# Row units beside the quarters of X and V instead of in bursts

**Profiler page.** One profiled execution on the slowest core, in us unless ns is written; L12 is line 12 of the kernel. 1 busy time (PEld: TensorE's weight loads), 2 busy tenths in 40 slices (PEclk: granted clock), 3 DMA queues, 4 the chain that ended last, 5 costly groups with the idle time before them and its releaser, 6 DMA issues.

```text
span 399.5 us, 11248 instructions; the slowest of 8 cores (385.9 to 399.5 us)
## 1 busy us (share of the span) xinstructions
PE 348.1 (87%) x5098; PEld 290.1 (73%) x5098; DVE 186.7 (47%) x375; ACT 122.9 (31%) x214; POOL 25.7 (6%) x44
## 2 busy tenths in 40 slices
PE   5999879988999669997599988999986899969792
PEld 5777768867888558887588876687976778658560
DVE  2683986290136902387022397768311082423243
ACT  3730655268423343255021156610000020000003
POOL 1031002021000000010000010000000010000000
PEclk9999889999999989999688888888888888889986
DMA  7999999656932792259843083469799999999801
GB/s 182 241 326 340 341 297 381 208 220 202 303 107 88 249 317 88 107 183 308 299 165 105 8 285 130 107 187 345 267 354 328 345 326 327 333 340 348 328 2 26
DMA packets 15983, 94.30 MB, mean 236 GB/s; under 512 B 2048, under 2 KB 2304, under 8 KB 5568
## 3 DMA queue, kind: packets, MB, share of 16 engines
q1 hardware_dynamic: 15936, 93.59, 69.6%
HBM read 93.32 MB, written 0.26 MB: 234 GB/s over the span
## 4 chain that ended last, share of the span: by engine, by line
PE 67%; issue 10%; DVE 9%; DMA 5%; SPq 4%; ACT 3%; POOLq 0%; POOL 0%; ACTq 0%; DVEq 0%
PE narrow L1010 29%; PE wide L987 8%; PE wide L988 8%; PE wide L989 8%; DMA raw<-units 5%; PE wide L1294 5%; DVE xs L661 4%; PE aux L1112 2%; SPq L322 1%; DVE wide L650 1%; PE aux L1127 1%; DVE wlo L602 1%; SPq L323 1%; PE aux L1073 1%; PE aux L1092 1%
## 5 line engine op out<-in xcount | busy, mean ns | idle before, releaser
L1010 PEld LDWEIGHTS narrow<-late,raw 128*64 128x64 f32 x1920 | 67.2, 152 | 18.9 <-issue 17.8
L1010 PE MATMUL narrow<-late,raw 128*64 128x66 f32 x1920 | 68.8, 238 | 13.7 <-issue 12.9
L602 DVE TENSOR_TENSOR wlo<-raw,whi 128x512 fp32r<-128x512 f32 x56 | 38.1, 688 | 85.4 <-ACT whi L425 85.4
L987 PE MATMUL wide<-t,whi 128*128 128x512 f32 x160 | 68.6, 429 | 4.0 <-DVE xs L661 2.0
L988 PE MATMUL wide<-t,whi 128*128 128x512 f32 x160 | 65.4, 409 | 0.0
L989 PE MATMUL wide<-t,wlo 128*128 128x512 f32 x160 | 65.1, 407 | 0.0
L425 ACT ACTIVATE whi<-raw 128x512 fp32r<-128x512 f32 x56 | 34.3, 627 | 84.9 <-PE wide L989 69.8
L1010 PE MATMUL narrow<-nwin,raw 128*64 128x66 f32 (+1 forms) x1408 | 47.5, 228 | 12.5 <-issue 12.5
L1010 PEld LDWEIGHTS narrow<-nwin,raw 128*64 128x64 f32 x1408 | 44.8, 142 | 17.3 <-issue 17.3
L987 PEld LDWEIGHTS wide<-t,whi 128*128 128x128 f32 x160 | 32.2, 201 | 12.8 <-issue 3.9
L661 DVE SCALAR_TENSOR_TENSOR xs<-wide,par,xs 128x511 f32<-128x511 f32 (+2 forms) x60 | 39.8, 736 | 0.0
(11 more groups left out here) (192 smaller groups left out, 345.8 us busy)
## 6 DMA issues: line engine op xcount, KB each, us to landing
raw<-units SPq DMA_DIRECT2D x81, 1024.0 KB, 8.9
raw<-units SPq DMA_DIRECT2D x8, 256.0 KB, 7.2
raw<-units SPq DMA_DIRECT2D x4, 512.0 KB, 13.7
seg<-x_cols SPq DMA_DIRECT2D x4, 256.0 KB, 7.8
xw<-x_cols SPq DMA_DIRECT2D x3, 256.0 KB, 6.8
v_bias<-biases SPq DMA_DIRECT2D x1, 512.0 KB, 27.7
xs<-spatial SPq DMA_DIRECT2D x1, 264.0 KB, 6.6
xs<-spatial_b SPq DMA_DIRECT2D x1, 264.0 KB, 7.3
```

Of the source, the lines that this page charges most:

```text
L602: V.tensor_tensor(low_unit(u)[:, part], loaded_unit(u)[:, part], high(q).bitcast(F32), ALU.subtract).then_inc(lo_ready, 1)
L987: MM(wide[:, f, :], high(q)[:, cut], th(k, 0, S), start=first, stop=False)
L1010: ins = MM(o[t * 64:(t + 1) * 64, f * n:(f + 1) * n], weights(u, kk, f * P + t * 64, f * P + (t + 1) * 64), rows(kk), start=first and kk = ...
```

**Starting point.**

| what | before |
|---|---|
| time, median of 3 runs | 401.17 us (398.45 to 407.32) |
| time of the profiled execution | 401.66 us |
| its span on the slowest core (core 0); the others | 399.5 us; 385.9 to 395.6 us |
| TensorE (matmul) busy | 348.1 us, 87% |
| VectorE, ScalarE, GpSimd busy | 186.7, 122.9, 25.7 us |
| moved by DMA | 94.30 MB, mean 236 GB/s |
| DMA share of 16 engines, 100 to 120 and 300 to 340 us | 0.60 and 0.97 |
| loading of one unit, 1024 KB, issue to landing | 8.9 us median |
| mean granted TensorE clock, core 0 and core 3 | 0.887 and 0.957 |

**Reference program.**

```python
n = rms_norm(h, norm1_w)
z, xbc, dt_raw, uv, gates = split(n @ w_in)
y_a = ssd_branch(z, xbc, dt_raw, ...)    # conv + silu on xbc, chunked scan, y * silu(z), rms_norm
y_b = sgu_branch(uv + uv_b, ...)         # gelu, layer_norm(v), u * (W_spatial v + b)
g_a, g_b = split(sigmoid(gates + b_gate))
h = h + (g_a * (y_a @ w_branch[:2048]) + g_b * (y_b @ w_branch[2048:])) @ w_out
n = rms_norm(h, norm2_w)
a_up, v_up = split(causal_dwconv(n @ w_up, conv_f_w, conv_f_b))
out = rms_norm(h + (silu(a_up) * v_up) @ w_down, final_norm_w)
```

**Modification.** The order of the units is changed so that one z unit (or, for X01, a u unit; for V1, two pa units) stands before each half of X and V, and TensorE takes a quarter of that row unit ahead of each quarter of the X or V unit. Branch A's four parts for each half of the channels are summed up in one PSUM bank instead of four times through VectorE into `pacc`; its gate is then multiplied in first, and the row factor `yrow` after. The four transposes of x (`place_rows`) come two in each of a group's X units instead of four in the second, and the scan follows inside the second unit. The instructions of ScalarE and VectorE are put in an order that goes with it.

```diff
-ORDER = ["B0", "B1", "C0", "C1", "z00", "z01", "X00", "X01", "u00", "u01", "u10", "u11", "z10", "z11", "X10", "X11",
-         "gb00", "gb01", "gb10", "gb11", "z20", "z21", "X20", "X21", "ga00", "ga01", "ga10", "ga11", "z30", "z31",
-         "pa00", "pa10", "X30", "X31", "pa01", "pa11", "V00", "V01", "V10", "V11", "pa02", "pa12", "pa03", "pa13",
+ORDER = ["B0", "B1", "C0", "C1", "z00", "z01", "X00", "u00", "X01", "u01", "u10", "u11", "z10", "X10", "z11", "X11",
+         "gb00", "gb01", "gb10", "gb11", "z20", "X20", "z21", "X21", "ga00", "ga01", "ga10", "ga11", "z30", "X30", "z31",
+         "X31", "pa00", "pa10", "pa01", "pa11", "V00", "V01", "pa02", "V10", "pa12", "V11", "pa03", "pa13",
...
-            def by_channels(n, between=lambda kk: None):
+            def by_channels(n, between=lambda kk: None, before=lambda kk: None):
 
                 u, half, group = U[SPLIT[n]], n % 2, n // 2
                 for kk in range(4):
+                    before(kk)
...
+            def beside(name, half):
+
+                return lambda kk: window_part(name, U[f"{name}{half}"], kk, half == 0, half == 1,
+                                              lambda kk: rows_of(4 * half + kk))
...
+            def branch_a_beside(c, q):
+
+                def part(kk):
+                    pe.wait_ge(ys_ready, q + 1)
+                    window_part(f"pa{c}", U[f"pa{c}{q}"], kk, q == 0, q == 3, lambda kk: ys[:, q % 3, kk, :])
+
+                return part
...
-            by_channels(2)
-            by_channels(3, b_rows)
+            by_channels(2, lambda kk: b_rows(kk - 2) if kk > 1 else None)
+            by_channels(3, lambda kk: b_rows(kk + 2) if kk < 2 else None, beside("u0", 0))
...
-            project("z1", 0)
-            project("z1", 1)
-            by_channels(4, at_second(decay_rows, 0))
-            by_channels(5, places(0))
-            project("gb0", 0)
-            scan(0)
-            project("gb0", 1)
-            project("gb1", 0)
-            project("gb1", 1)
-            project("z2", 0)
-            project("z2", 1)
...
+            by_channels(4, first_half(0), beside("z1", 0))
+            by_channels(5, second_half(0), beside("z1", 1))
+            for c in range(2):
+                project(f"gb{c}", 0)
+                project(f"gb{c}", 1)
+            by_channels(6, first_half(1), beside("z2", 0))
+            by_channels(7, second_half(1), beside("z2", 1))
...
-            v_unit(0, 0, at_second(decay_rows, 3))
-            v_unit(0, 1)
-            v_unit(1, 0, places(NG - 1))
-            scan(NG - 1)
+            v_unit(0, 0, lambda kk: decay_rows(NG - 1) if kk == 1 else None)
+            v_unit(0, 1, lambda kk: place_rows(NG - 1, kk))
+            v_unit(1, 0, lambda kk: scan(NG - 1) if kk == 2 else None, branch_a_beside(0, 2))
...
-            v_unit(1, 1)
-            branch_a(0, 2)
+            v_unit(1, 1, before=branch_a_beside(1, 2))
+            branch_a(0, 3)
             spatial_rows(0)
-            branch_a(1, 2)
             spatial_rows(1)
-            branch_a(0, 3)
+            branch_a(1, 3)
...
-            mix(0)
-            mix(1)
-            branch_a(1, 3)
...
             square_sums("ysq", sqacc, 4)
+            mix(0)
+            pe.wait_ge(y_diag_ready, 1)
+            row("yrow", y_diag)
+            mix(1)
```

On ScalarE and VectorE the same operations stand in another order; the parts that bear on the sum (`silus(NG, (0, 1))` are the first two of the last group's four):

```diff
             z_rows(0)
-            hi_to(13)
             act.wait_ge(dt_pre, 1)
             A(dex, du, ACT.Exp).then_inc(dt_exp, 1)
-            hi_to(14)
+            hi_to(13)
             act.wait_ge(dt_one, 1)
             A(dln, du, ACT.Ln).then_inc(dt_ln, 1)
-            hi_to(16)
+            hi_to(14)
             wait_taken(act, "C")
             A(cwin[:, :, :], cwin[:, :, :], ACT.Silu).then_inc(cwin_ready, 1)
...
-                silus(j + 1)
+                if j < NG - 1:
+                    silus(j + 1)
+                else:
+                    silus(NG, (0, 1))
+                    hi_to(8 * NG + 14)
+                    silus(NG, (2, 3))
+                    hi_to(8 * NG + 16)
...
-            def taps(n, tile):
+            def taps(n, tile, beside=0):
                 last = [None] * 4
                 for pair in ((0, 1), (2, 3)):
+                    if pair == (2, 3):
+                        lo_to(beside)
...
-                for t in range(NT):
-                    turned_x(j - 1, t)
-                    lo_to(8 * j + 17 + t)
+                lo_to(8 * j + 14)
+                turned_x(j - 1, 0)
+                lo_to(8 * j + 15)
+                turned_x(j - 1, 1)
+                lo_to(8 * j + 16)
+                turned_x(j - 1, 2)
+                lo_to(8 * j + 17)
+                turned_x(j - 1, 3)
+                lo_to(8 * j + 19)
                 norm_rows(j + 1, U[f"X{j}1"])
-                taps(j + 1, 4 * j)
+                taps(j + 1, 4 * j, 8 * j + 20)
```

More of the change, by code:

```diff
@@ L70 @@
 LOADS, HIGHS = 12, 4
-NARROW = ["C", "z0", "u0", "u1", "z1", "gb0", "gb1", "z2", "ga0", "ga1", "z3", "pa00", "pa10", "pa01", "pa11",
-          "pa02", "pa12", "pa03", "pa13", "pb0", "pb1", "wo0", "wo1"] + [f"up{i}" for i in range(FG)]
-ENDS = {g: U[g] if g.startswith("pa") else U[f"{g}:1"] if g.startswith("up") else U[f"{g}1"] for g in NARROW}
+NARROW = ["C", "z0", "u0", "u1", "z1", "gb0", "gb1", "z2", "ga0", "ga1", "z3", "pa0", "pa1",
+          "pb0", "pb1", "wo0", "wo1"] + [f"up{i}" for i in range(FG)]
+ENDS = {g: U[f"{g}3"] if g.startswith("pa") else U[f"{g}:1"] if g.startswith("up") else U[f"{g}1"] for g in NARROW}
 JOBS = ["dt", "dtt"] + [f"cb{t}" for t in range(NT)] + ["sums"] + [f"seg{c}" for c in range(8)]
@@ L80 @@
     JOBS += [f"e{_j}"] + [f"xt{_j}{t}" for t in range(NT)] + [f"off{_j}", f"yd{_j}"]
-JOBS += ["r0", "r1", "mix0", "mix1", "ysq", "yrow", "hsq", "hrow"]
+JOBS += ["r0", "r1", "ysq", "mix0", "yrow", "mix1", "hsq", "hrow"]
 J = {name: n for n, name in enumerate(JOBS)}
@@ L264, in build_program @@
         both_ready, vb_low, v_sum = sem("both_ready"), sem("vb_low"), sem("v_sum")
-        y_diag_ready, gates_scaled = sem("y_diag_ready"), sem("gates_scaled")
+        y_diag_ready = sem("y_diag_ready")
         m_done, h_done, n2_ready, h_sq = sem("m_done"), sem("h_done"), sem("n2_ready"), sem("h_sq")
@@ L336, in _ @@
                     sp_eng.dma_start(v_bias[:, :], bias_in.partition_broadcast(P)).then_inc(bias_in_place, 16)
-                if u == U["V10"] + LOADS:
+                if u == U["V01"] + LOADS:
                     wait_bank(sp_eng, f"xt{NG - 1}{PT}")
@@ L439, in first_taps, with silus @@
                       scale=col(C_CAW + 72 + tile + f)).then_inc(first_tap, 1)
-            def silus(n):
-                for f in range(4):
+            def silus(n, tiles=range(4)):
+                for f in tiles:
                     act.wait_ge(conv_ready, 4 * n + f + 1)
@@ L489, in _ @@
             for t in range(PT):
+                hi_to(15 + t)
                 wait_bank(act, f"cb{t}")
                 A(bc[:, t, :, :], bank4(f"cb{t}"), ACT.Copy).then_inc(free_bank(f"cb{t}"), 1)
-                hi_to(17 + t)
             hi_to(20)
@@ L497, in _ @@
               ACT.Exp).then_inc(free_bank("sums"), 1)
[L499 to L505, removed]
+            for c in range(8):
+                wait_bank(act, f"seg{c}")
+                A(seg[:, c * BLOCK4:(c + 1) * BLOCK4], bank(f"seg{c}")[:, 0:BLOCK4],
+                  ACT.Exp).then_inc(free_bank(f"seg{c}"), 1)
             per_channel("u", 0, ut, C_UB, GELU)
-            decays(4)
             per_channel("u", 1, ut, C_UB, GELU)
             silus(1)
-            z_rows(1)
             def decay_rows(j):
@@ L527, in _ @@
                 decay_rows(j - 1)
+                hi_to(8 * j + 19)
+                z_rows(j)
                 hi_to(8 * j + 20)
@@ L542, in _ @@
                           ACT.Copy).then_inc(both_ready, 1)
-                if j < NG - 1:
-                    z_rows(j + 1)
-            hi_to(8 * NG + 13)
             decay_rows(NG - 1)
@@ L562, in _ @@
             v_rows(0)
+            square_y(NG - 1)
             v_rows(1)
-            square_y(NG - 1)
             def square_h(c):
@@ L686, in _ @@
             V.scalar_tensor_tensor(du, dpre, -1.0, dpre, ALU.mult, ALU.min).then_inc(dt_pre, 1)
-            lo_to(13)
             wait_end(dve, "C")
@@ L712, in _ @@
             c_tap(0)
+            lo_to(13)
             dve.wait_ge(dt_one, 1)
@@ L725, in _ @@
                                    ALU.mult).then_inc(adt_ready, 1)
-            lo_to(19)
+            lo_to(18)
             wait_bank(dve, f"cb{PT}")
@@ L729, in _ @@
                             ALU.mult).then_inc(free_bank(f"cb{PT}"), 1)
-            lo_to(20)
+            lo_to(19)
             norm_rows(1, U["X01"])
-            taps(1, 0)
+            taps(1, 0, 20)
             wait_freed(dve, "sums")
@@ L772, in scan @@
                 if j == 3:
-                    wait_end(dve, "pa10")
+                    dve.wait_ge(units_done, U["pa10"] + 1)
```

(118 more changed lines are left out.)

**After the run.** The edit cost 2.5% of the run time.

The changed kernel takes 407.44 us (median of 4 runs, 406.49 to 410.95) against 402.55 us for the kernel before (median of 4, 398.45 to 407.32): a ratio of 1.0251, 95% interval 1.0147 to 1.0356. It is slower, by 2.5% by this ratio.

A forecast was written before the change was run, and what follows sets the result against it. The prediction took TensorE as the bound up to 260 us and loading after that. Its terms, -14 + 4.7 - 3 - 8 + 3 + 4.5 = -13, plus 2 us less of waits at V, gave 386 us, range 375 to 398.

The forecast's parts named there:

- TensorE's work stays the same: On TensorE, over the whole change: its work is unchanged, only two pa units move ahead of V's end; no cost added.
- TensorE starves for row units, and nearly all of 14 us come back: In row-unit bursts between X units, TensorE idles because units load too slowly; spreading z units returns nearly all of 14 us.
- The clock may stay at 1.0 in X3 and V: 8 us: In X3 and V, some 60 us at clock 0.81 may run at 1.0 without starvation: 8 us of a possible 11 gained.
- Two pa units ahead of V's end: +4.7 - 3: Before V's end, two pa units add 4.7 us; the shorter path from there to branch B gives back 3 us.
- 3 us of waiting for C's silu at X00: In X00's second half, B is turned already and may wait for C's silu, though that comes earlier: 3 us allowed.
- 4.5 us for less covered taps at the three groups after it: At each of three groups, shorter bursts cover the taps less: 1.5 us each, 4.5 us lost.
- The tail: At the kernel's end, the tail's loads start earlier by as much as is gained before, and its rate stays.
- The way to the other side: Row quarters wait on ScalarE and VectorE, 2 to 3 us per X half, and the clock falls: 406 us; slower 0.08.

**Why the prediction was wrong.**

**What made the kernel slower.** TensorE's detours from the 512-column products to the row units' small products with 64 weight columns, and back. The change made 36 of them. By the starts of the matmuls 29 cost about 0.31 us each (0.25 where the quarter follows B's small products with C, `b_rows`, which the prediction calls turning B), 8.8 us in all, on an engine that sets the time up to branch B. The other seven were free: three follow a burst, and four stand right behind small products of the scan that are of the same kind; there a quarter adds 0.47 us, no more than in a burst. With the row units taken whole, 27 detours fewer and all else as changed, the kernel took 399.59 us and not 407.44, and was even with the kernel before (ratio 1.000, 0.9944 to 1.0056). With 28 more, by cutting each quarter beside an X half in two, the ratio went from 1.025 to 1.050. In both directions the way from the start of X0 to branch B changed by 0.35 us a detour; with the whole units 2.7 us of the 9.4 are shorter waits for instructions.

**The step that failed: "TensorE's work stays the same".** The matmuls are the same 5,098, and the prediction took their time from bursts, where a row unit of 64 matmuls takes 2.02 us. Taken in quarters between wide products it takes 2.02 and up to four detours, about 3.3 us. Nine units were moved so, and the prediction put their detours at nothing.

**The step that failed as well: TensorE starves for row units, and nearly all of 14 us come back.** The idle times were real, their cause was read wrongly. At DMA shares up to 0.97 (but 0.51 and 0.59 in two of its four windows) the prediction took it for granted that the units were late. They were waits for TensorE's own instructions: the idle times stand a block of 256 instructions apart, most of them in the middle of a unit, where nothing is waited for, and when 64 instructions were put ahead of the work in the kernel before, they came 32 matmuls earlier in it. Nearly all of them (128 of 134) end 1.1 to 1.7 us after an instruction packet has. The mark was in the chain of waits already: 125 to 128 matmuls between one "issue" and the next. In a burst 128 matmuls take 3.95 us, and a block does not always come in that time; that the unit loads on the same DMA engines delay it is likely but was not tested. As two bursts of four units were left, and a third of four after X3, such waits went only from 14.7 us on core 0 to 10.2 on core 5 over these stretches; counted on all cores between 100 and 265 us, by their place in the stream, the median went from 11.5 to 9.2 us, and from the start of X0 to branch B from 13.3 to 9.2. This term gave 2 to 4.5 us instead of 14.

The Trainium skill, "Runtime: NRT & Kernel Launch", section Instruction fetch mechanics, has the blocks of 16 KB or 256 instructions, and says that crossing a boundary is mostly hidden. The trace agrees on the size (40 packets, 0.66 MB) and not on the rest: on core 0 it cost up to 4.2 us at one boundary.

**The clock may stay at 1.0 in X3 and V: 8 us.** On the slowest core it nearly did: 0.81 on core 0 before became 1.00 in X3 and 0.91 in V on core 5. But the 0.81 was read from one core. Before, the windows from 200 to 255 us show this for core 0:

```profile
200.00:255.00 55.00, 52.08 (x406) 42.56 (x403) 29.49 (x50) 23.14 (x35) 1.22 (x1) 0.81 0.41 139
```

and this for core 2:

```profile
200.00:255.00 55.00, 48.37 (x470) 38.75 (x470) 36.60 (x63) 24.92 (x38) 1.20 (x1) 1.00 0.43 156
```

Core 1 had 0.81 as well, the other five 0.97 to 1.00. Where most cores had nothing to win, whichever of them is slowest then sets the time; the medians show no gain in X3 (24.4 us before with no row unit beside it; 31.3 after, with seven quarters). Earlier, between X0 and X1, the clock got worse. The windows from 80 to 100 us, core 0 before and core 5 after:

```profile
80.00:100.00 20.00, 17.59 (x388) 14.09 (x389) 10.62 (x18) 15.00 (x28) 4.35 (x6) 1.00 0.61 212
80.00:100.00 20.00, 17.90 (x201) 12.72 (x202) 11.82 (x19) 8.46 (x16) 4.84 (x6) 0.91 0.45 159
```

Before, all eight cores had 1.00 there; after, seven of them 0.91, some 1.8 us (0.09 of 20 us). The fall follows a wait of TensorE for ScalarE's `er`, 2.1 us where it was 1.1, since the u unit that had filled this time now stands beside X01. That the longer wait brings the lower clock is argued, not tested.

**Two pa units ahead of V's end: +4.7 - 3.** V got 5 us longer (29.2 to 34.2), about as priced; two units in a burst are 4.0. From V's end to branch B the kernel gained 1.7 us (16.2 to 14.5), not 3. The chain after V's end, on core 5, with start, us, what:

```profile
273.34 0.75 DVE seg L815
...
276.15 1.21 DVE bns L827 x2
...
278.28 0.71 POOL rsy L359
...
279.75 0.80 DVE seg L849
...
285.68 2.16 PE aux L1242 x32
287.84 11.59 PE narrow L1004 x330
```

V's rows, their statistics, the root on GpSimd and the normalisation follow each other on VectorE, and the second half of the spatial products ends 14.5 us after V. Before, branch A's four units ran in the shade of this chain, while TensorE had to wait for it anyway; the change left two there. Putting the two back behind V took V from 34.2 to 29.7 us and lengthened the way behind it by 3 us, a gain of 1.5 us at branch B, and the kernel took 404.29 us (ratio to before 1.0119, 0.9978 to 1.026).

**3 us of waiting for C's silu at X00, and 4.5 us for less covered taps at the three groups after it.** C's silu came at 63.4 us instead of 66.5:

```profile
63.43 0.42 ACT L487 ACTIVATE cwin<-cwin 128x264 f32<-128x264 f32 x1
```

and B was turned right after, at 64.0 us, 0.23 us behind the product before it: no wait. X00 got 2.5 us longer (13.7 to 16.2), of which two of B's four turns are 1.7; with B back in X01 alone, on top of whole row units, nothing was won at X10. At X1 to X3, where 1.5 us each was allowed, no product waited for the convolution on any core, before or after. What grew is the wait of X0 for the convolution of B, ahead of X00 and in it: from 2.1 to 4.0 us, the medians of the cores.

**The tail.** The prediction let the tail keep its rate, and it did: from branch B to the end 120.7 us before and 119.7 after. So the end follows branch B, and a loss or gain ahead of it reaches the time nearly whole.

**The way to the other side** that the prediction named came out near its 406 us, by another road, so that its number was luck: it had the row quarters wait on ScalarE and VectorE, 2 to 3 us for each X half. Waits of TensorE other than for instructions were no longer after than before, some 4 us between 100 and 265 us (medians of the cores), and none of them stood in X1 to X3.

What stays open: from the start of X0 to branch B the changed kernel took 11.4 us longer (222.3 before, 233.7 after, medians of the cores' own differences). The detours are 8.8 and the waits for instructions fell by 4.1, so some 6.7 came from elsewhere. Two pieces are seen, the shade behind V (4.0 us of units put ahead, 1.7 got back) and the clock between X0 and X1 (1.8); the rest was not taken apart. Nor is it shown why whole row units, with 5 us fewer waits for instructions than before in that stretch (6.5, not 11.5), are only even with the kernel before. The detours that are left (1.1 us by the starts), the shorter shade behind V (about 2 us at branch B) and the clock between X0 and X1 (0.91 on seven cores there too) would cover it, but with the two pa units and B's turns back as well, the waits for instructions rose again to 10.5 us, and this was not taken apart.

**What to carry to other kernels.**

Small work slipped between large products is not always free on TensorE: take the price of a detour from the starts of neighbouring matmuls, with and without it, count the detours, and slip in fewer, larger pieces or put them beside small products of the same kind. An idle engine beside busy DMA engines is not yet starved of data: look whether the idle times stand a fixed number of instructions apart, whether an instruction packet ended just before, and whether the program waits for anything at that place. Read the clock on all cores before counting on it.

**What the runs showed of the hardware.**

A detour from 512-column products with 128 weight columns to the row units' float32 products of 66 columns with 64, and back, costs about as much around 8 matmuls as around 16 (0.33 and 0.31 us), as ten matmuls of a burst (0.032 us each). Neither 64 columns by themselves nor float32 does it: V's single 64-column product costs no more than its neighbours (0.23 us), and the eight float32 matmuls of one `b_rows`, with 128 columns, add 0.91 us, their own 0.11 us each. Which property of the row units' products it is was not tested. And TensorE's own instructions, 0.66 MB in 40 packets beside 93.59 MB of loads, cost it 9 to 12 us between 100 and 265 us, and 14 to 19 us behind 290 us, in waits (medians of the cores, before and after).
